# ScalarE table sets loaded by hand, and a Newton step behind the Exp of the group and output norms

### What does this kernel compute?

```python
def _rmsnorm(x, g):
    xf = x.astype(jnp.float32)
    xf = xf * lax.rsqrt(jnp.mean(xf * xf, axis=-1, keepdims=True) + EPS)
    return (xf * g.astype(jnp.float32)).astype(x.dtype)
...
    logf = jax.nn.log_sigmoid((zf + b_forget).astype(jnp.float32))
...
    yn = yf * lax.rsqrt(jnp.mean(yf * yf, axis=-1, keepdims=True) + EPS)   # group norm, per head
...
    o_b = (jax.nn.silu(g_r.astype(jnp.float32)) * yn.reshape(b, t, RET_V_WIDTH)).astype(g_r.dtype)
...
    merged = jax.nn.sigmoid(gate_a) * (o_a @ w_branch[:FOX_WIDTH]) + jax.nn.sigmoid(gate_b) * (o_b @ w_branch[FOX_WIDTH:])
```

### What does the change do?

The loads of table sets are written into ScalarE's program by hand, ten in all. One set that holds both Ln and Exp serves the group norms, the forget logits, the attention and the output norms. Where the Exp of a group or output norm ran, its result is now taken as a first guess r, and VectorE puts one Newton step behind it: r (1.5 - 0.5 (mean + eps) r r), in three operations, reading the sum of squares from the PSUM bank.

```diff
+        act.preload_act_table_set("natural_log")
         act.wait_ge(x_first_loaded, 16)
         nc.scalar.activation(mem["sq_first"][:], mem["x_first"][:], ACT.Square).then_inc(first_squared, 1)
...
         act.wait_ge(first_logged, 1)
+        act.preload_act_table_set("exp_and_others")
         nc.scalar.activation(mem["rs_first"][:], mem["rs_first"][:], ACT.Exp, scale=-0.5).then_inc(first_inverted, 1)
...
+        act.preload_act_table_set("natural_log")
         for s, (t0, w) in enumerate(SLABS):
...
+        act.preload_act_table_set("exp_and_others")
         act.wait_ge(logged, NS)
         nc.scalar.activation(mem["rs"][:], mem["rs"][:], ACT.Exp, scale=-0.5).then_inc(inverted, 1)
+        act.preload_act_table_set("sigmoid_and_others")
...
         hf_hi(1)
+        act.preload_act_table_set("natural_log_exp_and_others")
...
-            nc.scalar.activation(mem["ry"][:], mem["ry"][:], ACT.Exp, scale=-0.5).then_inc(y_inverted, 1)
+            nc.scalar.activation(mem["ry"][:], mem["ry"][:], ACT.Exp, scale=-0.5).then_inc(y_guessed, 1)
...
             else:
+                act.preload_act_table_set("sigmoid_and_others")
                 for o in range(4):
                     merge_gate(o)
...
+        act.preload_act_table_set("natural_log_exp_and_others")
         act.wait_ge(maxed, HF + 1)
...
+        act.preload_act_table_set("sigmoid_and_others")
         for o in range(GA_FIRST, 2 * DC):
             merge_gate(o)
+        act.preload_act_table_set("natural_log_exp_and_others")
         act.wait_ge(pv_done, PAIRS + 1)
...
-            nc.scalar.activation(mem["rs_o"][:], mem["rs_o"][:], ACT.Exp, scale=-0.5).then_inc(o_inverted, 1)
+            nc.scalar.activation(mem["rs_o"][:], mem["rs_o"][:], ACT.Exp, scale=-0.5).then_inc(o_guessed, 1)
...
         def normalise(i):
             own = slice(NV * i, NV * i + NV)
+            dve.wait_ge(y_guessed, i + 1)
+            nc.vector.scalar_tensor_tensor(mem["y_step"][:], mem["ry"][:], -0.5 / DV, mem["ry"][:], ALU.mult, ALU.mult)\
+                .then_inc(y_corrected, 1)
+            dve.wait_ge(y_corrected, 2 * i + 1)
+            nc.vector.scalar_tensor_tensor(mem["y_step"][:], bank(0, M), EPS * DV, mem["y_step"][:], ALU.add, ALU.mult)\
+                .then_inc(y_corrected, 1)
+            dve.wait_ge(y_corrected, 2 * i + 2)
+            nc.vector.scalar_tensor_tensor(mem["ry"][:], mem["y_step"][:], 1.5, mem["ry"][:], ALU.add, ALU.mult).then_inc(y_inverted, 1)
             dve.wait_ge(y_inverted, i + 1)
...
-        dve.wait_ge(o_inverted, 1)
+        def correct(nth):
+            dve.wait_ge(o_guessed, nth + 1)
+            nc.vector.scalar_tensor_tensor(mem["o_step"][:], mem["rs_o"][:], -0.5 / D, mem["rs_o"][:], ALU.mult, ALU.mult)\
+                .then_inc(o_corrected, 1)
+            dve.wait_ge(o_corrected, 2 * nth + 1)
+            nc.vector.scalar_tensor_tensor(mem["o_step"][:], bank(0, M), EPS * D, mem["o_step"][:], ALU.add, ALU.mult)\
+                .then_inc(o_corrected, 1)
+            dve.wait_ge(o_corrected, 2 * nth + 2)
+            nc.vector.scalar_tensor_tensor(mem["rs_o"][:], mem["o_step"][:], 1.5, mem["rs_o"][:], ALU.add, ALU.mult).then_inc(o_inverted, 1)
+            dve.wait_ge(o_inverted, nth + 1)
+        correct(0)
...
-        dve.wait_ge(o_inverted, 2)
+        correct(1)
...
         def y_sum(i):
             pe.wait_ge(y_squared, i + 1)
             if i >= 1:
-                pe.wait_ge(y_logged, i)
+                pe.wait_ge(y_corrected, 2 * i)
```

More of the change, by code:

```diff
@@ L178, in memory @@
     place("y", [P, HR * NV, M]); place("ob", [P, HR * NV, M]); place("sq_y", [P, NV, M]); place("ry", [P, M])
-    place("state", [P, NV, 2 * P]); place("state_t", [P, NV, P])
+    place("state", [P, NV, 2 * P]); place("state_t", [P, NV, P]); place("y_step", [P, M])
     at[0] = base
@@ L203, in memory @@
     place("u", [P, DFF // P, M]); place("relu", [P, 3, M]); place("rs_o", [P, M])
-    place("es", [P, SKEYS]); place("ps_t", [P, 3, P])
+    place("es", [P, SKEYS]); place("ps_t", [P, 3, P]); place("o_step", [P, M])
     assert at[0] <= h_end
@@ L243, in build @@
         sem("y_squared"), sem("y_total"), sem("y_logged"), sem("y_inverted"), sem("y_normed"), sem("ob_ready"))
+    y_guessed, y_corrected, o_guessed, o_corrected = (sem("y_guessed"), sem("y_corrected"), sem("o_guessed"),
+                                                      sem("o_corrected"))
     q_hi_ready, q_lo_ready, fox_zeroed = sem("q_hi_ready"), sem("q_lo_ready"), sem("fox_zeroed")
```

### Where does the old version spend its time?

How to read it: one execution, slowest core, us unless ns; L and a number is a source line. 1 busy time by engine, 2 the same in 40 slices (tenths; PEclk the granted TensorE clock), 3 DMA queues, 4 the chain that set the end, 5 groups by cost and what they waited for, 6 DMA issues and landing times.

```text
span 841.1 us, 12835 instructions; the slowest of 8 cores (834.2 to 841.1 us)
## 1 busy us (share of the span) xinstructions
PE 792.1 (94%) x5542; PEld 764.3 (91%) x5542; DVE 301.4 (36%) x607; ACT 223.2 (27%) x402; POOL 76.9 (9%) x83
## 2 busy tenths in 40 slices
PE   1779999997999999999999999999999998999995
PEld 1679999997888999999999999999999898999995
DVE  0597342235542123117454554553632031111001
ACT  3642011102121035216434433432433002111001
POOL 2031342320000001001000000000000000000000
PEclk9899999999999999999999999999999998999999
DMA  8773112046220378880110110110136685888882
GB/s 257 264 233 105 47 55 71 26 127 232 83 83 11 104 241 269 287 281 30 55 37 19 56 56 2 55 55 1 55 110 212 216 268 189 258 286 281 278 277 100
DMA packets 34728, 119.34 MB, mean 142 GB/s; under 512 B 4256, under 2 KB 6368, under 8 KB 34672
## 3 DMA queue, kind: packets, MB, share of 16 engines
q1 hardware_dynamic: 32112, 110.57, 40.2%
q0 software_dynamic: 1840, 5.70, 2.2%
q10 hardware_dynamic: 720, 2.25, 0.8%
HBM read 115.84 MB, written 2.66 MB: 141 GB/s over the span
## 4 chain that ended last, share of the span: by engine, by line
PE 87%; DVE 6%; DMA 3%; ACT 2%; issue 1%; SPq 0%; DVEq 0%; ACTq 0%
PE psum L1029 34%; PE psum L1047 33%; PE psum L1160 5%; PE psum L1281 2%; DMA x<-in_x_t 2%; PE psum L1119 2%; PE psum L1152 2%; DVE x L712 2%; PE psum L1270 2%; DMA ring<-in_w_ret 1%; PE psum L1263 1%; PE psum L1238 1%; PE psum L1218 1%; DVE rs L683 1%; PE psum L1260 1%; PE psum L1180 1%
## 5 line engine op out<-in xcount | busy, mean ns | idle before, releaser
L1047 PE MATMUL psum<-h,w_hi 128*128 128x384 f32 (+1 forms) x1152 | 282.3, 329 | 2.3 <-DVE k_st L906 1.7
L1047 PEld LDWEIGHTS psum<-h,w_hi 128*128 128x128 f32 x1152 | 202.5, 188 | 4.4 <-issue 4.2
L1047 PE MATMUL psum<-h,w_lo 128*128 128x384 f32 (+1 forms) x576 | 188.4, 327 | 0.0
L1029 PE MATMUL psum<-h_own,ring 128*128 128x136 f32 x768 | 99.3, 292 | 20.0 <-DVE h_own L689 10.1
L1029 PEld LDWEIGHTS psum<-h_own,ring 128*128 128x128 f32 x768 | 96.9, 201 | 22.4 <-issue 15.9
L1047 PEld LDWEIGHTS psum<-h,w_lo 128*128 128x128 f32 x576 | 108.2, 188 | 0.0
L1029 PE MATMUL psum<-h,ring 128*128 128x136 f32 x512 | 62.5, 287 | 3.3 <-DVE h L999 3.3
L1029 PEld LDWEIGHTS psum<-h,ring 128*128 128x128 f32 x512 | 62.3, 198 | 3.5 <-issue 3.5
L1029 PE MATMUL psum<-u,ring 128*128 128x136 f32 x512 | 60.5, 279 | 0.0
L1029 PEld LDWEIGHTS psum<-u,ring 128*128 128x128 f32 x512 | 59.8, 190 | 0.0
L424 ACT ACTIVATE w_hi<-ring 128x1024 fp32r<-128x1024 f32 x25 | 26.5, 1060 | 88.8 <-PE psum L1047 64.0
(11 more groups left out here) (213 smaller groups left out, 970.1 us busy)
## 6 DMA issues: line engine op xcount, KB each, us to landing
ring<-in_w_common SPq DMA_DIRECT2D x125, 512.0 KB, 4.7
ring<-in_w_ret SPq DMA_DIRECT2D x68, 512.0 KB, 5.1
hf<-in_x_rows SPq DMA_DIRECT2D x8, 576.0 KB, 4.2
x<-in_x_t ACTq DMA_DIRECT2D x4, 544.0 KB, 16.5
x<-in_x_t SPq DMA_DIRECT2D x4, 544.0 KB, 18.8
table<-in_table POOLq DMA_DIRECT2D x4, 512.0 KB, 3.6
out_v<-v_t SPq DMA_DIRECT2D x8, 96.0 KB, 1.7
out_k<-k_own POOLq DMA_DIRECT2D x2, 384.0 KB, 5.1
```

The source lines that it names most:

```text
L1029: last = mm(out, w[:, c * P:(c + 1) * P], rhs(c), start=start and c == 0, stop=stop and c == DC - 1)
L1047: last = mm(out, a[:, c, 0:rows], mem["h"][:, b, c, t0:t0 + w], start=(c == 0 and m == 0), stop=(c == DC - 1 and m == 2))
```

### What were the times without the change?

| | before |
|---|---|
| device time, median of 3 runs | 849.17 us (848.41 to 870.46) |
| profiled execution, span of its slowest core | 841.1 us |
| spans of the 8 cores in it | 834.2 to 841.1 us |
| PE, matmuls busy | 792.1 us, 94% |
| DVE busy | 301.4 us, 36% |
| ACT busy | 223.2 us, 27% |
| ACT table loads | 23, of 1,283 ns each |
| chain that ended last | PE 87%, DVE 6%, DMA 3%, ACT 2% |

### What did the forecast say?

TensorE is busy 94% of the span, so only loads where it stands still for ScalarE count. Output norms 2.0, last group norm 0.3, start 2.6, zf 1.3: 6.2 us, less 0.8, gives 843.8 us, range 840.5 to 848.0.

### Faster or slower?

Run time went down by 0.71%.

| | before | after |
|---|---|---|
| device time, median | 850.8 us (19 runs) | 841.82 us (19 runs) |
| ratio | | 0.9929, 95% interval 0.9908 to 0.995 |
| mean span of the 8 cores, over executions | 840.3 us (32 executions) | 834.9 us (18 executions) |
| slowest core, mean over the same | 845.7 us | 839.5 us |
| profiled execution, span of its slowest core | 841.1 us | 837.3 us |

The change makes the kernel 0.7% faster: 0.9929 x 849.17 = 843.1 us on the scale of the table of the kernel before. Within one execution the spans of the eight cores scatter by some 3.5 us (standard deviation) around their mean, and the time follows the slowest of eight, so the mean over cores and executions is the finer measure: 840.3 - 834.9 = 5.4 us, with a standard error of 0.3 us.

The account below looks back on a forecast made before the run.

Parts of the forecast that it names:

- Each output norm: First output norm (ahead of h2) and final norm: two loads out, Newton step about 1.0 us in, 1.0 us won each.
- The forget logits: At the Exp of zf, the forget logits: the common set drops one table load from the chain of waits, 1.3 us won.
- The last group norm: At the last group norm's Exp: load of 1.3 us dropped, Newton step of 1.0 us added, 0.3 us won.
- The start: Loads ahead of first Ln and first Sigmoid move into ScalarE's waiting time: 2.6 us won; 0.8 us taken off the sum.
- The other loads: Loads removed at group norms 1 to 3 and the gates lie beside running matmuls and should bring nothing.
- Latency is all that a wait costs: Unstated assumption throughout the sum: each removed wait of TensorE counts with its own length only; no clock gain was forecast.
- The way to the other side: Strongest contrary case: start's two loads return as waits for weights, each Newton step costs 2 us instead of 1.0; 851 us.
- the three steps that the sum counts: Newton steps at the first output norm, the final norm and the last group norm, estimated at 1.0 us each.

### Why the prediction came out right in sum, and where its steps did not

The prediction was 843.8 us with a range of 840.5 to 848.0; the measured ratio of 0.9929 makes 843.1 us of the 849.17 that it started from. The main cause of the gain is that loads of table sets (1.28 us each) no longer stand between ScalarE's work and a TensorE that waits for it, above all at the two output norms: with separate loads put back there the kernel lost 5.2 us of mean core span, against 5.4 us that the whole change had won. The Newton step takes 3.8 us of such gains back (with it left out everywhere the mean span fell by that much). That the sum came out so near is in part luck: gains from TensorE's clock, which were not forecast, and one added load, which was overlooked, about cancelled.

- *Each output norm gains 1.0 us, two loads less against three VectorE operations more.* Right to the hundredth: from last square to first product 2.66 us against 3.66, and 1.66 us without the three operations. The Trainium skill, ScalarE: Activation LUTs, section "What ACT_TABLE_LOAD costs", gives 1283 ns for the load and some 1380 ns of drain with it, 2.66 us for a switch. The 1.28 us of the load agree with every load of these traces; the drain does not show here. In the kernel before, an Ln followed its load at 705.62, 0.01 us behind the load's end, and two loads put back in front of a norm cost 2.0 us, of which 0.6 us of the first was covered by the column sum. The measurement decides: here a switch cost its 1.28 us.

- *The forget logits gain 1.3 us, for one load.* The load stood ahead of their Ln and not of their Exp, as the prediction has it, which changes nothing in the time. The gain was too small: 1.9 us in the mean (35.1 to 33.2 us from their first matmul to the first turn of the attention's values). TensorE waits here too, and before, three of eight cores had their granted clock lowered in it and took 1.6 us longer; after, none. With only the start's loads placed by hand in the kernel before, again three of eight took 36.0 us or more, and in every kernel without this load all eight took 33.1 to 33.3 us, so it is the missing load that does it.

- *The last group norm gains 0.3 us, a load of 1.3 us less against a Newton step of 1.0 us.* The difference came out, as the stretch around it went from 100.0 to 99.7 us, but both terms were too large: with the Newton step left out the stretch took 99.2 us in the mean, and on the quickest core it took 99.8 us before, 99.5 in the change and 99.0 without the step. So the step costs some 0.5 us there and the load had cost 0.8.

- *The start gains 2.6 us, less 0.8 for transfers and VectorE.* Near for the mean core, with both parts larger: with these two loads put back the mean span rose by 2.2 us (error 0.4); with them alone ahead of use in the kernel before it fell by 1.2 us (error 0.6). Ahead of the first key matmul TensorE waited 3.7 us less for ScalarE and VectorE than before and 2.0 us more for weights. For the slowest core neither run shows a gain that can be told from none.

- *The other loads bring nothing.* No stretch shows a gain from those taken out (the attention pairs took 233.3 and 233.4 us). The step that failed is that the list held no added load. The change writes a load between the last gate and ScalarE's copy of o_fox, and TensorE waits for that copy: its idle time there went from 0.52 to 1.95 us on every core. With this load moved behind the copy the kernel gained 1.9 us of mean span (error 0.3), the ratio to the kernel before being 0.9912. The prediction read the removed loads off the chain of waits, which can't show one that isn't there yet; each added line had to be laid against the old timeline as well.

- *Latency is all that a wait costs.* Not said, but the sum was made so. Ahead of the up projection TensorE stood idle for 3.30 us before and for 2.30 us after; its granted clock behind that was at the lower level for a time on all eight cores before and on four after, and the stretch of the MLP that follows took 123.4 against 122.1 us (over all profiled kernels with these two gaps 123.5 and 122.4). This gain of some 1.3 us that was not forecast, and the 0.6 us at the forget logits, about cancelled the load that was overlooked (1.9 us). The Trainium skill, TensorE: Matmul & The Clock Gate, section "What's actually happening", says that the clock is gated to 1.2 GHz when the engine has been idle. The traces agree, with a granted clock of 0.50 of full in the 4 us behind the gap of 3.30 us on four of the eight cores.

- *The way to the other side: the start's gain comes back as waits for weights and each Newton step costs 2 us, which gives 851 us.* With the three steps that the sum counts, these terms leave 0.6 of the 6.2 us, which is 848.6 us and not 851. Of the two, the waits for weights came in part (2.0 us more ahead of the first key matmul, 0.7 us more behind it); a Newton step took 1.0 us.

The parts, each the difference of mean span in a kernel that changed it or the change in its own stretch, add up to: start -2.2, output norms' loads -5.2, forget logits -1.9, last group norm's load -0.8 (0.3 net and 0.5 for its Newton step), added load +1.9, Newton steps +3.8, in all -4.4 us. The sum has a standard error of 0.9 us, so the 5.4 us measured are a little more than it explains, by 1.0 us; what makes that stays open.

### What carries over to other kernels?

A table load costs its 1.28 us only where TensorE ends up waiting for it, so put hand-written loads behind the last thing that another engine waits for and ahead of ScalarE's own next wait; check the added ones on the old timeline, not only the removed ones on the chain of waits. Short dependent steps at a point where TensorE stands still (three operations of 136 columns, 1.0 us) cost their whole length. A wait taken away can give back more than itself where it also keeps TensorE's clock up, and less where TensorE then waits for weights: at the start, 2.0 of 3.7 us went that way.

### What did the runs show of the hardware?

How often the granted clock was below full in the stretch behind a gap of TensorE, counted over the cores of the profiled executions:

| place | idle time of TensorE | cores with a lowered clock |
|---|---|---|
| first o_fox matmul | 0.52 us | 0 of 24 |
| first o_fox matmul | 1.95 us | 10 of 32 |
| first h2 matmul | 1.30 us | 1 of 8 |
| first h2 matmul | 2.30 us | 14 of 24 |
| first h2 matmul | 3.30 us | 16 of 16 |
| first h2 matmul | 4.30 us | 8 of 8 |

The same kernel shows both outcomes on different cores, and in these counts the share rises with the gap; a gap of 1.95 us was already enough on a third of the cores. Each h2 gap is preceded by another of 0.5 us, with two short matmuls between. In the stretch of the MLP the loss where the clock fell was about 1.5 us (122.8 against 121.3 us) and up to 3.5 us (124.8). The mean of the stretch was 121.6, 122.4, 123.5 and 122.9 us behind gaps of 1.30, 2.30, 3.30 and 4.30 us, so the loss did not go on rising with the gap; why is open. I had not expected that a wait's cost could be paid a second time in a stretch behind it that does not hold it.
